# Residual stages whose last outputs are made in two column ranges, with the next norm taken range by range

## The chip, the cores and the metric

The kernel runs on one core of a Trainium2 chip. The metric is the device time of one execution, in microseconds (us). Shorter is better. The engines are named as in the profile: PE (TensorE), DVE (VectorE), ACT (ScalarE), POOL (GpSimd) and SP (SyncE, which here only issues DMAs).

## What is computed

A two-layer decoder trunk in float32 over 1024 prompt rows and 8 x 8 sample rows that share all weights. Cut to the stages that the change touches:

```
for l in range(DEPTH):                                    # DEPTH = 2, D_MODEL = 1024
    hn = modnorm(x, norm_mix_g[l], sh1, sc1)
    out = rglru_block(hn) if l == 0 else attention(hn)    # each ends in an output projection
    x = x + (1 + g1) * out
    hn = modnorm(x, norm_ffn_g[l], sh2, sc2)              # x * rsqrt(mean(x^2)) * gain + shift
    out = (gelu(g) * v) @ w_down                          # g, v = conv(hn @ w_up), D_FF = 3072
    x = x + (1 + g2) * out
    if l == 0: k, v, log f = modnorm(x, ...) @ kv_w
y = rmsnorm(x) * final_norm_g
```

## The kernel before, in words

**Layout.** The residual stream X lies transposed in SBUF: 8 tiles (k = 0 to 7) of 128 channels by T = 1090 columns, of which 1024 are prompt rows, 2 are padding and 64 are sample rows. An *output* is one such tile of a product. PE makes it in three pieces of 342, 342 and 406 columns (`PIECES`), each in a PSUM bank of its own. There are two PSUM slots of three banks, s = 0 and 1; `ready0/1` say that a slot holds an output, `free0/1` that it has been read.

**Precision.** Every operand is split into a high and a low part, and each product is three: high x high, low x high, high x low (`job`). HH and HL are the parts of the normed activations, AH and AL those of the FFN's hidden ones, YH and YL, OH and OL those that go into the output projections. A matmul loads its own 128 x 128 weights.

**Weights.** They come as *units* of 128 x 1024 numbers, 512 KB each, in a fixed stream. SP fetches a unit into WRAW[u] (u = 0, 1 in turn) once the unit two before it has been split; POOL splits it into WH[u] and WL[u] (L604: WH = WRAW + 0; L607: WL = WRAW - WH) once the former user of that buffer has been reported: by ACT (`used_act`), by DVE at the moment when it turns to the output (`used_dve`), or by PE (`used_pe`). In the output projection of layer 0 a unit holds half an output's weights (5 of 10 contraction tiles), in that of layer 1 a whole output's, in a down projection the four contraction tiles of two outputs.

**The residual stage.** For each output DVE does XS = PSUM x gate for the samples (L1590), X += gate x PSUM for the prompt (L1592) and X += XS (L1595); ACT squares the tile into SQ (L1125); DVE adds the squares into ACC (L1518).

**The norm.** `sums` on PE adds ACC and the last two SQ over the partitions; `rms` on DVE and `roots` on ACT turn that into reciprocal roots in SV; `spread` on PE brings them to all partitions; ACT copies them to RS (L1137). Then, tile by tile, DVE makes TN = X x gain x RS (L1540, L1547), ACT makes HH = TN + shift (L1150, L1155), and DVE makes HL = TN + shift - HH (L1563). `two_units` on PE is the first pair of outputs that reads them: it takes tile 0 in pieces as they come, and works on both outputs together for tiles 0 to 4 and then finishes output 0 and output 1 in turn. At that time POOL has long split both of its units.

This happens at five places. Four of them follow a residual stage: the norm behind layer 0's output projection, the one behind layer 0's last down projection (it feeds the key/value products, where a product with the forget weights LFH, LFL comes third), the one behind layer 1's output projection, and the final one, which feeds no product: DVE scales the eight tiles and ACT issues the stores of y.

**The last down projection** of a layer (`last_down`) must wait for the last of the 24 hidden tiles. It therefore multiplies three of four contraction tiles of its first unit before it waits for AL.

## Time and profile before

| | |
|---|---|
| median of 3 runs (lowest to highest) | 3160.69 us (3159.98 to 3162.97) |
| the profiled execution: its own time, its span | 3157.55 us, 3156.1 us |
| PE busy, share of the span | 3003.4 us, 95% |
| DVE busy | 1391.6 us, 44% |
| ACT busy | 870.6 us, 28% |
| POOL busy | 1132.0 us, 36% |
| mean granted TensorE clock | 0.981 of full |
| read from HBM | 253.00 MB |

A matmul of the profile is shown with its modelled end, which overlaps the next one's start; the pace is therefore read from the distance of starts. In a timeline row the number in brackets is how long the engine stood idle before it, and what ended that.

### The profile page before, as it was taken

How to read it: one execution, taken by the hardware profiler on the slowest of the kernel's cores; microseconds unless marked ns; L12 is line 12 of the kernel's file. 1: busy time of each engine (PE TensorE's matmuls, PEld its weight loads, DVE VectorE, ACT ScalarE, POOL GpSimd, SP SyncE). 2: the span in 40 equal slices, each digit the busy share in tenths (PEclk: the TensorE clock that was granted, in tenths of full speed). 3: DMA queues.
4: the chain of work that ended last, by engine and by line, in shares of the span. 5: the costliest groups of instructions: out<-in, count | busy, mean ns of one | idle time of the engine just before them, and what ended most of it. 6: DMA issues, size and time to landing. Idle time of an engine off the chain costs nothing.

```text
span 3156.1 us, 48823 instructions
## 1 busy us (share of the span) xinstructions
PE 3003.4 (95%) x19182; PEld 2809.9 (89%) x19182; DVE 1391.6 (44%) x2011; ACT 870.6 (28%) x1464; POOL 1132.0 (36%) x569
## 2 busy tenths in 40 slices
PE   6999999899999999998999899889899999999996
PEld 4878789899999999997999867658899999999996
DVE  6454672543434444445103266542543434344445
ACT  3233440341212212123212155541341212121122
POOL 1322236333333333333333255533333333333331
PEclk8999999999999999999999899999999999999998
DMA  6666222111111111111534464673111111111111
GB/s 224 248 217 237 76 89 70 53 40 47 40 47 41 45 46 40 46 41 42 166 140 167 138 146 99 181 313 145 40 47 42 45 46 40 47 40 47 40 47 69
DMA packets 100217, 294.60 MB, mean 93 GB/s; under 512 B 15008, under 2 KB 16416, under 8 KB 99856
## 3 DMA queue, kind: packets, MB, share of 16 engines
q1 hardware_dynamic: 86368, 243.53, 23.2%
q10 hardware_dynamic: 13744, 49.61, 4.5%
q8 instruction: 73, 1.20, 0.2%
q14 instruction: 32, 0.26, 0.0%
HBM read 253.00 MB, written 40.10 MB: 93 GB/s over the span
## 4 chain that ended last, share of the span: by engine, by line
PE 44%; issue 28%; POOL 9%; DVE 2%; ACT 2%; DMA 1%; SPq 0%; POOLq 0%; ACTq 0%; DVEq 0%
PE PS L675 35%; POOL WH L604 5%; POOL WL L607 4%; PE PS L983 2%; PE PS L966 2%; PE PS L950 1%; PE PS L951 1%; PE PS L693 1%; ACT PX L1411 1%; DMA KB<-in_cache_k 0%; PE PS L1029 0%; PE PS L997 0%; DVE X L2036 0%; DMA Q<-logs 0%; PE PS L952 0%
## 5 line engine op out<-in xcount | busy, mean ns | idle before, releaser
L604 POOL TENSOR_TENSOR WH<-WRAW,ZERO 128x1024 fp32r<-128x1024 f32 x212 | 413.6, 1951 | 1783.5 <-ACTq L1116 1267.1
L675 PE MATMUL PS<-HH,WH 128*128 128x342 f32 (+1 forms) x3120 | 692.5, 330 | 8.2 <-ACT YG L1204 3.1
L675 PE MATMUL PS<-HL,WH 128*128 128x342 f32 (+1 forms) x3120 | 692.1, 330 | 0.0
L675 PE MATMUL PS<-HH,WL 128*128 128x342 f32 (+1 forms) x3120 | 690.0, 329 | 0.0
L675 PEld LDWEIGHTS PS<-HH,WH 128*128 128x128 f32 x3120 | 551.2, 189 | 16.8 <-issue 13.9
L607 POOL TENSOR_TENSOR WL<-WRAW,WH 128x1024 fp32r<-128x1024 f32 x212 | 550.5, 2597 | 16.7
L675 PEld LDWEIGHTS PS<-HH,WL 128*128 128x128 f32 x3120 | 554.0, 189 | 1.6
L675 PEld LDWEIGHTS PS<-HL,WH 128*128 128x128 f32 x3120 | 554.8, 189 | 0.2
L1809 DVE SCALAR_TENSOR_TENSOR FC<-FU,FCW,FC 128x1026 f32<-128x1026 f32 x96 | 239.9, 2499 | 572.6 <-ACT FC L1263 572.6
L675 PE MATMUL PS<-AH,WH 128*128 128x342 f32 (+1 forms) x1152 | 256.2, 331 | 7.1 <-DVE AL L1827 4.9
L675 PE MATMUL PS<-AH,WL 128*128 128x342 f32 (+1 forms) x1152 | 254.9, 329 | 0.0
L1258 ACT ACTIVATE FU<-PS 128x1026 f32<-128x1026 f32 x96 | 98.7, 1028 | 565.6 <-PE PS L675 564.4
L675 PE MATMUL PS<-AL,WH 128*128 128x342 f32 (+1 forms) x1152 | 254.6, 329 | 0.0
L1590 DVE TENSOR_TENSOR XS<-PS,MOD 128x64 f32<-128x64 f32 x112 | 25.1, 224 | 488.9 <-PE PS L675 487.1
L1267 ACT ACTIVATE AH<-FC 128x1090 f32 (+1 forms) x48 | 53.7, 1118 | 660.3 <-DVE FC L1825 660.3
L675 PEld LDWEIGHTS PS<-AH,WH 128*128 128x128 f32 x1152 | 204.2, 189 | 9.4 <-DVE AL L1827 5.6
L675 PEld LDWEIGHTS PS<-AH,WL 128*128 128x128 f32 x1152 | 204.9, 189 | 0.9
L675 PEld LDWEIGHTS PS<-AL,WH 128*128 128x128 f32 x1152 | 204.7, 189 | 0.3
L1592 DVE SCALAR_TENSOR_TENSOR X<-PS,MOD,X 128x1026 f32 (+1 forms) x112 | 143.8, 1284 | 0.4 <-issue 0.3
L1817 DVE SCALAR_TENSOR_TENSOR FC<-FU,FCW,FC 128x1026 f32<-128x1026 f32 x96 | 127.8, 1331 | 0.0
L1125 ACT ACTIVATE SQ<-X 128x1090 f32 x40 | 44.5, 1116 | 288.1 <-DVE X L1595 276.0
L1925 DVE TENSOR_REDUCE NEGM<-PS 128x1 f32<-128x896 f32 (+7 forms) x128 | 96.6, 755 | 47.3 <-PE PS L952 46.1
(267 smaller groups left out, 3572.8 us busy)
## 6 DMA issues: line engine op xcount, KB each, us to landing
WRAW<-in_wstream SPq DMA_DIRECT2D x212, 512.0 KB, 3.5
MS<-in_mod_w SPq DMA_DIRECT2D x96, 512.0 KB, 6.9
KB<-in_cache_k SPq DMA_DIRECT2D x32, 512.0 KB, 8.4
VB<-in_cache_v SPq DMA_DIRECT2D x32, 512.0 KB, 8.5
...
out_kv<-STG ACTq DMA_DIRECT2D x16, 545.0 KB, 3.1
MU<-in_mod_w SPq DMA_DIRECT2D x16, 512.0 KB, 13.3
```

Source lines behind the costliest of these rows:

```text
L604: pool.tensor_tensor(WH[:, u, :], WRAW[:, u, :], ZERO[:].broadcast_to([P, UNIT]), ALU.add).then_inc(hi.sem, 1)
L607: pool.tensor_tensor(WL[:, u, :], WRAW[:, u, :], WH[:, u, :].bitcast(F32), ALU.subtract).then_inc(S["split_done"], 1)
L675: mm = pe.matmul(PS[:, o:o + hi - lo], lhs(n), rhs[:, k, lo:hi], start=first and n == 0 and m == 0, stop=last and n == len(kts) - 1 and m ...
L966: mm = pe.transpose(PS[:, o + n * P:o + (n + 1) * P], tile[:, w_ + kt * P:w_ + (kt + 1) * P], ID[:])
L983: mm = pe.matmul(PS[rows, o + c:o + end], VS[p % 2][:, kt, rows], PT[:, e, st % RING, c:end], start=(i == 0 and c == lo), stop=True, skip_ ...
L1125: act.activation(SQ[:, u, :], X[:, i * 2 + u, :], ACT.Square).then_inc(S["act_sq"], 1)
L1258: act.activation(three(FU[:, s, 2:2 + S0]), prompt(s), ACT.Copy)
L1267: act.activation(AH[:, c, :], FC[:, 0, :], ACT.Copy).then_inc(S["f_hi"], 1)
L1592: STT(three(X[:, k, 0:S0]), prompt(s), MOD[:, gate + k, 0:1], three(X[:, k, 0:S0]), ALU.mult, ALU.add).then_inc(free[s], 1)
L1809: STT(FC[:, s, 0:S0], FU[:, s, 1:1 + S0], FCW[:, idx, 1:2], FC[:, s, 0:S0], ALU.mult, ALU.add)\
L1817: STT(FC[:, s, 0:S0], FU[:, s, 0:S0], FCW[:, idx, 0:1], FC[:, s, 0:S0], ALU.mult, ALU.add)
L1925: dve.tensor_reduce(NEGM[:, t % 16:t % 16 + 1], PS[:, 1024 * e:1024 * e + (qt + 1) * P], AX_X, ALU.max, negate=True).then_inc(S["max_done" ...
```

## The change

The columns are cut at 684 into a *first range* (pieces 1 and 2) and a *second range* (piece 3: 342 prompt columns and the 64 samples). In the two output projections the last 4 outputs, in the last down projections all 8, are made in the first range and then, with their weights fetched and split again, in the second. While PE makes the second range, the norm of the first is carried out; `tail_order` writes the order of DVE and ACT out by hand.

```diff
+CUT = 2 * PC
+FIRST, SECOND = (0, CUT), (CUT, T)
+ALL, HEAD, TAIL = (0, 1, 2), (0, 1), (2,)
+WA, WB = CUT // 4, 102
+SPLIT_OUT, SPLIT_FFN = 4, KT
+OUT_STREAM = U_OUT + 2 * SPLIT_OUT
+EXTRA_FFN = KT // 2
+def lag(split):
+    return 2 if split == KT else 1
+def tail_order(split, final=False):
+    if final:
+        first = [("f", k) for k in range(KT)]
+        second = [("F", k) for k in range(KT)]
+    else:
+        first = [("t", 0)] + [x for k in range(1, KT) for x in (("t", k), ("l", k - 1))] + [("l", KT - 1)]
+        second = [("samples", 0), ("T", 0), ("T", 1), ("low_samples", 0), ("L", 0)]
+        second += [x for k in range(2, KT) for x in (("T", k), ("L", k - 1))] + [("L", KT - 1)]
+    order, each = [("res", 0), ("var", 0), ("newton", 0)], 1 if split == KT else 3
+    for i in range(1, split):
+        order.append(("res", i))
+        if i >= lag(split):
+            order, first = order + first[:each], first[each:]
+    order += first[:3] + [("var", 1)] + first[3:4] + [("newton", 1)] + first[4:]
+    return order + second
...
+        half_unit = RH * P
+        order = [("AA", RT), ("PPDD", OUT_STREAM // 4 - 1, half_unit), ("PP", 1, half_unit), ("DD", 1), ("AA", GC),
+                 (group, NG - 1), ("DD", KT // 4 + EXTRA_FFN // 2), "logs", ("AA", KT),
+                 ("AA", KT // 2 - 1), None, ("AA", 1), ("DD", (KT + SPLIT_OUT) // 2), ("AA", GC), (group, NG - 1),
+                 ("DD", KT // 4 + EXTRA_FFN // 2 - 1)]
...
+        def second_range(split, outputs):
+            for i, _ in enumerate(outputs):
+                if i == 0:
+                    first_sums(split)
+                if i == lag(split):
+                    first_spread()
+                if i >= lag(split):
+                    second_sum(split, i - lag(split))
+        def first_pair(split):
...
+            for u in range(2):
+                pe.wait_ge(split_.sem, split_.next())
+                pe.wait_ge(free[u].sem, free[u].next())
+            for k in range(KT + 1):
+                if k < KT:
+                    pe.wait_ge(hh.sem, hh.next())
+                    highs(k, HEAD)
+                if k:
+                    pe.wait_ge(hn.sem, hn.next())
+                    lows(k - 1, HEAD)
+                if k == 1:
+                    for i in range(split - lag(split), split):
+                        second_sum(split, i)
+                if k == 4:
+                    second_spread()
+            pe.wait_ge(his.sem, his.next())
...
-            last_down()
+            last_first_range()
+            second_range(SPLIT_FFN, last_second_range())
...
+        def residual_second(s, k, gate, per_unit):
+            got(s)
+            if s == 1 or per_unit == 1:
+                dve.sem_inc(S["used_dve"], 1)
+            TT(req(XS[:, s, :]), req(sample(s)), bc_t(MOD[:, gate + k, 1:NV]), ALU.mult)\
+              .then_inc(me.sem, 1)
+            STT(X[:, k, CUT:S0], prompt(s)[:, 2, :], MOD[:, gate + k, 0:1], X[:, k, CUT:S0],
+                ALU.mult, ALU.add).then_inc(free[s], 1)
+            dve.wait_ge(me.sem, me.next())
+            TT(X[:, k, S0:T], X[:, k, S0:T], XS[:, s, :], ALU.add).then_inc(S["x_done"], 1)
...
+                elif what in ("t", "T"):
+                    a, b = (0, CUT) if what == "t" else (CUT, S0)
+                    STT(HS[:, k, a:b], X[:, k, a:b], MOD[:, sc + k, 0:1], RS[:, a:b], ALU.mult, ALU.mult)\
+                        .then_inc(S["dve_tn"], 1)
+                elif what in ("l", "L"):
+                    a, b = (0, CUT) if what == "l" else (CUT, S0)
+                    dve.wait_ge(hi.sem, hi.next())
+                    STT(HL[:, k, a:b], HS[:, k, a:b], MOD[:, sh + k, 0:1], HH[:, k, a:b].bitcast(F32),
+                        ALU.add, ALU.subtract).then_inc(los.sem, 1)
```

In the output projection of layer 0 POOL now splits 640 of a unit's 1024 columns, the ones that hold weights; SP still fetches the whole unit. `last_first_range` is `last_down` with `cs=HEAD`. In the final norm the stores of y go out per tile and range.

The order on DVE from the sixth to the last output of layer 0's last down projection on. Before, where HL and HH are still to come, the rows are (X, XS, ACC, SQ, SV, TN as above; a row's bracket is what it waits for):

```order
L1595 TENSOR_TENSOR X<-X,XS 128x64 [waits dve_self]
L1518 TENSOR_TENSOR ACC<-ACC,SQ 128x1090 [waits act_sq]
L1590 TENSOR_TENSOR XS<-PS,MOD 128x64 [waits dve_acc,ready1]
L1592 SCALAR_TENSOR_TENSOR X<-PS,MOD,X 128x1026
L1595 TENSOR_TENSOR X<-X,XS 128x64 [waits dve_self]
L1528 TENSOR_SCALAR SV<-PS 128x273 [waits x_done,ready0]
L1531 SCALAR_TENSOR_TENSOR SV<-SV 128x273 [waits rs_root,dve_var]
```

Of the change, the same engine in the second range, from the sixth output (`ready1`) to the last; HS takes the place of TN:

```order
L2029 TENSOR_TENSOR XS<-PS,MOD 128x64 [waits ready1]
L2031 SCALAR_TENSOR_TENSOR X<-PS,MOD,X 128x342
L2034 TENSOR_TENSOR X<-X,XS 128x64 [waits dve_self]
L2085 SCALAR_TENSOR_TENSOR HS<-X,MOD,RS 128x684
L2029 TENSOR_TENSOR XS<-PS,MOD 128x64 [waits ready0]
L2031 SCALAR_TENSOR_TENSOR X<-PS,MOD,X 128x342
L2034 TENSOR_TENSOR X<-X,XS 128x64 [waits dve_self]
L2090 SCALAR_TENSOR_TENSOR HL<-HS,MOD,HH 128x684 [waits act_hi]
L2029 TENSOR_TENSOR XS<-PS,MOD 128x64 [waits ready1]
L2031 SCALAR_TENSOR_TENSOR X<-PS,MOD,X 128x342
L2034 TENSOR_TENSOR X<-X,XS 128x64 [waits dve_self]
L2085 SCALAR_TENSOR_TENSOR HS<-X,MOD,RS 128x684
```

The norm's tiles now stand between the outputs' residuals, so that an output's XS row, at which the weight buffer is reported as used, stands behind them.

The order on PE at the first pair behind the same stage. Before, the first product of the normed tiles waits for a quarter of tile 0 and one unit:

```order
L762 MATMUL PS<-SV,ONES 128x273 [waits rs_rows]
L762 MATMUL PS<-SV,ONES 128x273 x3
L693 MATMUL PS<-HH,WH 128x342 [waits hi_part,split_done]
L693 MATMUL PS<-HH,WL 128x342
L693 MATMUL PS<-HH,WH 128x342 [waits hi_part]
```

Of the change, the end of the second range (L742), and the first product, which waits for both units and both slots; the sums of the last two outputs come behind tile 0's low part:

```order
L742 MATMUL PS<-AL,WH 128x406
L742 MATMUL PS<-AH,WL 128x406
L862 MATMUL PS<-SQ,ONES 32x102 [waits act_sq]
L862 MATMUL PS<-SQ,ONES 32x102 x3
L892 MATMUL PS<-HH,WH 128x342 [waits free1,split_done,act_hi,free0]
...
L900 MATMUL PS<-HL,WH 128x342 [waits dve_lo]
L900 MATMUL PS<-HL,WH 128x342 x3
L862 MATMUL PS<-SQ,ONES 32x102 [waits act_sq]
```

Where one `job` waited for a piece of HH and one split, everything now waits for two splits. The end of the same pair, its last second-range matmuls, with the forget weights behind:

```order
L900 MATMUL PS<-HL,WH 128x406
L892 MATMUL PS<-HH,WH 128x406
L892 MATMUL PS<-HH,WL 128x406
L900 MATMUL PS<-HL,WH 128x406
L1094 MATMUL PS<-HH,LFH 16x342 [waits free0,lf_w_split]
```

Output 0 is complete nine of these matmuls before output 1 (tiles 5 to 7 of output 1 come last); before, it was 27 matmuls, of all three pieces.

## Rows read from the trace of the kernel before

**Rows 1.** The page: busy time of PE and its weight loads

```profile
PE 3003.4 (95%) x19182; PEld 2809.9 (89%) x19182; DVE 1391.6 (44%) x2011; ACT 870.6 (28%) x1464; POOL 1132.0 (36%) x569
```

**Rows 2.** Timeline of PE, norm behind layer 0's output projection

```profile
571.47 0.67 PE L749 MATMUL PS<-ACC,ONES 128*32 128x273 f32 x8
...
609.80 0.42 PE L675 MATMUL PS<-HH,WH 128*128 128x342 f32 x1
```

**Rows 3.** Timeline of PE, last down projection of layer 0 and behind

```profile
1404.97 0.66 PE L675 MATMUL PS<-AH,WH 128*128 128x342 f32 x3
1405.47 0.66 PE L675 MATMUL PS<-AL,WH 128*128 128x342 f32 x3
...
1416.65 0.77 PE L675 MATMUL PS<-AH,WH 128*128 128x342 f32 x3 [2.47 <-DVE AL L1827]
1420.09 0.74 PE L675 MATMUL PS<-AH,WH 128*128 128x342 f32 x3 [0.20 <-DVE X L1592]
...
1457.39 0.66 PE L675 MATMUL PS<-AH,WL 128*128 128x342 f32 x3
...
1497.49 0.66 PE L911 MATMUL PS<-HH,LFH 128*16 128x342 f32 x3
```

**Rows 4.** Windows at layer 0's output norm: stretch, length, busy times, granted clock, DMA share

```profile
582.00:586.00 4.00, 3.63 (x11) 2.96 (x12) 3.74 (x7) 2.27 (x5) 0.00 (x0) 0.50 0.00 0
...
587.00:590.00 3.00, 2.73 (x16) 2.41 (x14) 2.96 (x4) 0.92 (x1) 0.00 (x0) 1.00 0.00 0
```

**Rows 5.** Timeline of PE, single matmuls of the third piece

```profile
587.08 0.35 PE L693 MATMUL PS<-HH,WH 128*128 128x406 f32 x1
587.27 0.35 PE L693 MATMUL PS<-HH,WL 128*128 128x406 f32 x1
```

**Rows 6.** Timeline of POOL, two splits in layer 0's last down

```profile
1447.20 1.89 POOL L604 TENSOR_TENSOR WH<-WRAW,ZERO 128x1024 fp32r<-128x1024 f32 x1 [7.27 <-DVEq L1589]
1449.17 3.47 POOL L607 TENSOR_TENSOR WL<-WRAW,WH 128x1024 fp32r<-128x1024 f32 x1
...
1461.50 2.35 POOL L607 TENSOR_TENSOR WL<-WRAW,WH 128x1024 fp32r<-128x1024 f32 x1
```

**Rows 7.** Timeline of POOL, a split beside DVE's taps

```profile
2282.87 2.70 POOL L604 TENSOR_TENSOR WH<-WRAW,ZERO 128x1024 fp32r<-128x1024 f32 x1
```

**Rows 8.** Timeline of DVE in the same microseconds

```profile
2282.46 1.36 DVE L1809 SCALAR_TENSOR_TENSOR FC<-FU,FCW,FC 128x1026 f32<-128x1026 f32 x1 [5.10 <-ACT FC L1263]
2283.74 1.91 DVE L1811 SCALAR_TENSOR_TENSOR FC<-FU,FCW,FC 128x64 f32<-128x64 f32 x1
```

**Rows 9.** Groups by line, DVE: busy time and mean ns of one

```profile
L1592 DVE SCALAR_TENSOR_TENSOR X<-PS,MOD,X 128x1026 f32 (+1 forms) x112 | 143.8, 1284 | 0.4 <-issue 0.3
...
L1873 DVE TENSOR_TENSOR SLO<-PS,SHI 128x684 fp32r<-128x684 f32 x8 | 7.0, 871 | 67.6 <-ACTq L1323 67.6
```

**Rows 10.** DMA issues: count, size, median us to landing

```profile
WRAW<-in_wstream SPq DMA_DIRECT2D x212, 512.0 KB, 3.5
...
out_yT<-X ACTq DMA_DIRECT2D x8, 545.0 KB, 4.0
```

**Rows 11.** Timeline of ACT behind the pair of layer 0's FFN

```profile
605.29 1.28 ACT L1258 ACT_TABLE_LOAD   x1 [2.44 <-PE PS L693]
...
608.81 0.41 ACT L1263 ACTIVATE FC<-PS,FCW 128x64 f32<-128x64 f32 x1
```

**Rows 12.** Timeline of POOL at the same place

```profile
607.27 2.40 POOL L607 TENSOR_TENSOR WL<-WRAW,WH 128x1024 fp32r<-128x1024 f32 x1
```

**Rows 13.** Timeline of PE around layer 1's output projection's norm

```profile
2243.99 0.66 PE L675 MATMUL PS<-OH,WL 128*128 128x342 f32 x3
...
2282.86 0.76 PE L675 MATMUL PS<-HH,WH 128*128 128x342 f32 x3
```

**Rows 14.** Timeline of PE, second unit of layer 1's last down

```profile
3093.16 0.74 PE L675 MATMUL PS<-AH,WH 128*128 128x342 f32 x3 [0.20 <-DVE X L1592]
```

**Rows 15.** Timeline of DVE at the end of the kernel

```profile
3141.30 10.21 DVE L2036 SCALAR_TENSOR_TENSOR X<-X,NGAIN,RS 128x1090 f32<-128x1090 f32 x8 [2.79 <-ACT RS L1137]
```

More of the change, by code:

```diff
@@ L416, in three, with two, stats @@
         return ap.rearrange("p (b x) -> p b x", b=3)
+    def two(ap):
+        return ap.rearrange("p (b x) -> p b x", b=2)
+    def stats(part):
+        return [SVN[:, n, WA * part:WA * part + (WB if part else WA)] for n in range(3)]
     def prompt(slot, rows=P):
@@ L1090, in _, with attended @@
         pe.wait_ge(S["o_ready"], KT)
-        proj(OH, OL, KT // 2)
-        norm()
+        proj(OH, OL, (KT - SPLIT_OUT) // 2)
+        def attended(cs):
+            for n in range(SPLIT_OUT):
+                u = n % 2
+                pe.wait_ge(split.sem, split.next())
+                pe.wait_ge(free[u].sem, free[u].next())
+                job(u, tiles(WH, u), tiles(WL, u), OH, OL, range(KT), cs=cs).then_inc(ready[u], 1)
+                yield u
+        for _ in attended(HEAD):
+            pass
+        second_range(SPLIT_OUT, attended(TAIL))
+        first_pair(SPLIT_OUT)
         ffn()
-        norm()
+        for i in range(SPLIT_FFN - lag(SPLIT_FFN), SPLIT_FFN):
+            second_sum(SPLIT_FFN, i)
+        second_spread()
     @block.scalar
@@ L1244, in _ @@
         for s in range(2):
-            ready[s].next(KT // 2)
+            ready[s].next((KT + SPLIT_OUT) // 2)
         act_rdy = Count(S["act_ready"])
@@ L1283, in ffn @@
                     chunk(g * GC + c + (GC + 1), c + 1)
-            down()
+            for s in range(2):
+                ready[s].next(KT // 2 + SPLIT_FFN // 2)
             x_done.next((NG - 1) * KT)
-            squares(x_done)
+            first_squares(SPLIT_FFN)
             act.dma_start(O["fst"][layer], FST[:]).then_inc(S["ffn_out"], 16)
+            tail(5 if layer else 2, SPLIT_FFN, outputs=layer == 1)
             act.wait_ge(stores.sem, stores.next(16))
-        squares(x_done)
         ffn(0)
-        norm(2)
         out = [Count(S[f"kv_out{n}"]) for n in range(2)]
@@ new lines, in first_residuals @@
+        def first_residuals(gate, split, per_unit):
+            chain(dve.memset(ACC[:], 0.0))
+            for k in range(KT):
+                if k < KT - split:
+                    residual(k % 2, k, gate, per_unit)
+                else:
+                    residual_first(k % 2, k, gate, per_unit)
+                if 0 < k < KT - 1:
+                    end = T if k - 1 < KT - split else CUT
+                    dve.wait_ge(sq.sem, sq.next())
+                    TT(ACC[:, 0:end], ACC[:, 0:end], SQ[:, (k - 1) % 2, 0:end], ALU.add).then_inc(accs.sem, 1)
+                    dve.wait_ge(accs.sem, accs.next())
+            sq.next(2 + split)
+            accs.next(2 + split)
+            xdone.next(KT)
@@ L1844, in ffn @@
             dve.wait_ge(S["act_ready"], FT * (layer + 1) + 1)
-            last_residuals(gate, 2)
-            dve.wait_ge(xdone.sem, xdone.next(NG * KT))
+            xdone.next((NG - 1) * KT)
+            first_residuals(gate, SPLIT_FFN, 2)
+            tail(5 if layer else 2, gate, SPLIT_FFN, 2, outputs=layer == 1)
         ffn(0)
-        norm(2)
         def forget_logs():
```

309 lines of the change are left out of this document (233 added, 76 removed).

## The prediction

> **What bounds the kernel now.** The page's busy times come first: PE is busy for 95% of the span and no other engine for half of it [rows 1]. So only two things can move the time: PE's own work, and the places where PE stands. The waits and the timeline of PE show those at the norms. Behind layer 0's output projection the sums start at 571.47 and the third unit's product at 609.80 [rows 2]. The pair of outputs between them is 144 matmuls, 24.1 us at PE's pace of three in 0.50 us [rows 3]; so the place costs 609.80 - 571.4 - 24.1 = 14.3 us. A part of that is the clock: the windows show it at half (1.2 GHz) until about 586, 4 us into the pair, and at full behind [rows 4]; 4 us at half pace lose 2 us. Behind layer 0's last down the last products start at 1457.39 and end half a microsecond later, and the forget product starts at 1497.49 [rows 3]: 39.6 - 24.1 = 15.5 us lost. One more loss there is the 2.47 us for AL [rows 3].
>
> **PE's work.** The number of matmuls and columns stays as it is, each matmul loads its own weights anyway, and a piece of 406 takes 0.185 us alone [rows 5], 342 so (0.50 - 0.185) / 2 = 0.158. Added are small sums, 0.3 to 1 us each, mostly in PE's idle time. Passing over the outputs twice costs PE nothing. It costs 8 + 4 + 4 + 4 = 20 more units (8 of them for half outputs): 20 fetches of 512 KB on SP's queue, where nothing else stands behind them, and 12 x 4.3 + 8 x 2.8 = 74 us on POOL. Both have room over the span, POOL being busy for 36% [rows 1], but not at the norms, where they come in a row.
>
> **POOL.** A unit takes 1.89 + 0.08 + 2.35 = 4.3 us to split when DVE is quiet, and 5.4 when DVE adds squares meanwhile (3.47 for WL) [rows 6]. The cause shows in the taps: WH takes 2.70, as its start lies 0.9 us inside a DVE operation with two SBUF inputs that ends at 2283.82 [rows 7, 8], and DVE's next one, of 64 columns, takes 1.91 and ends with WH [rows 8]. The two do not run together; each waits until the other's instruction is over. The residual from PSUM (L1592) keeps 1.28 [rows 9]. The new HS and HL operations have two SBUF inputs, and 684 columns take 0.87 in the nearest row [rows 9]. The Trainium skill (GPSIMD Engine Reference, Key points) says that GpSimd shares its SBUF interfaces with VectorE and contends with instructions that have two SBUF inputs; it gives no price. Read as both going on at a slower pace, it would take about half of the 10 us that exclusion costs below, and the whole sum would be +13, an estimate by that page; the sum here goes by the rows, which show full exclusion.
>
> **Layer 0's last down, step by step** (t = 0 where the second unit starts, 1420.09). F = first-range units, S = second-range, N = the pair behind.
> - The first unit's three tiles before AL are 0.63 of the work: 9.05 us shrink to 5.7. AL comes no earlier, so PE waits 5.8 us instead of 2.47, and the 3.3 us of products come later. After the idle time of rows 2 the clock was at half; I take 2 us for that (bounds 0 and 2).
> - F is 48 x 0.158 = 7.6 us, plus 0.5 for a free slot; the last ends at 23.8. DVE reports it used after a residual (0.87), an add (0.87) and handshakes, at 25.3.
> - S is 24 x 0.185 = 4.4 us on PE: POOL's bare 4.3 just keeps up, and has five splits to do in a row (S1, S2, S3, N0, N1). Between them it waits for DVE to reach the odd output's XS row, behind an HS or HL that itself waited for POOL. Following both queues in turn (a residual is 0.2 + 0.44 from PSUM and 0.15 with two SBUF inputs, HS and HL are 0.87, a split 4.4 with its handshakes): S1 25.3 to 29.7. Newton's three operations, ready at 29.0, wait for its WL; then comes the residual of output 1, and S0's buffer is free at 30.9: S2 31.0 to 35.5. DVE's X += XS of output 1 waits until 33.0, that of output 2 until 35.5, HS of tile 0 ends at 36.5, and only then comes output 3's XS: S3 36.7 to 41.2. HS of tile 1 waits until 41.2; output 4's residual, HL of tile 0 and output 5 follow: N0 44.0 to 48.5. HS of tile 2 waits until 48.5; output 6, HL of tile 1, output 7: N1 51.3 to 55.8.
> - PE's second range ends at 48.2. `first_pair` waits for both units: PE stands 7.7 us, resumes at half clock (2 us), and makes the pair in 24.1 + 1.0 for sums.
> - From 1416.65: 2 + 2.5 + 55.9 + 25.1 + 2 = 87.5 us, against 80.8 before [rows 3]: **+6.7**. Without exclusion N1 ends at 52.4: +3.2.
>
> **The third product.** Before, the pair's output 0 is complete 4.5 us before output 1 (27 matmuls), just time for ACT's evacuation (605.29 to 609.22) [rows 11] and POOL's split, which ends at 609.67 [rows 12]; PE goes on at 609.80. Now output 0 is complete only 9 x 0.185 = 1.7 us before. ACT's 3.9 and POOL's 4.4 us run side by side, so the split ends 0.1 + 4.4 - 1.7 = 2.8 us after the pair, 2.9 against the 0 of before: **+2.9** behind each output projection, +2.6 at the forget product (its slot must be read), 8.4 together. Nothing fills it: the queue behind is this one product.
>
> **Layer 0's output projection.** Tail: 8 half units of 15 x 0.185 = 2.8 us on PE; a split is 0.625 x 4.3 + handshakes = 2.9 and the fetch 3.5 [rows 10] still a whole unit; a buffer's fetch and split in turn are 6.4 us per two half units, against PE's 5.6. From the end of the first range: PE's tail ends at 27.2 (22.2 of work), the third residual comes at 23.8, so N0, a whole unit, is split from 24.4 to 28.9 (an X += XS is let in between its two halves). DVE's HS then waits until 28.9, and HS, HL, HS stand ahead of the last residual (ready at 26.8): N1 31.7 to 36.2. PE stands 9 us. Then the pair with sums and clock, 24.9 + 2: 36.3 + 26.9 = 63.2, against 22.2 + 38.4 before [rows 2]: **+2.6** (without exclusion -0.5).
>
> **Layer 1's output projection.** Tail 4 x 4.4 on PE; splits of the tail units T start at 0.3, 4.8 and 10.5 (each when the output two before is taken), of N0 at 17.8 (the third residual stands behind HS, HS, HL, and these behind T3's WL, which ends at 15.0), and of N1 at 25.0, again behind HS, HL, HS: 29.4. PE is done at 21.9 and stands 7.6 us. 29.5 + 24.9 + 2 = 56.4 against 17.8 + 38.5 [rows 13]: **0** (without exclusion -3.7).
>
> **The end.** From the second unit's start 3093.16 [rows 14] to the span's end before: 62.9. After: PE ends at 47.8 (no N units); residual, square, sums to 49.9; DVE finishes the first range's tiles at 51.4; root and newton 53.4, spread and RS 55.6, eight tiles of 406 columns 59.6 (before 10.21 for whole ones [rows 15]), store 2.5 (4.0 for whole tiles [rows 10]): 62.3. With the first unit's -0.9 and the 2 us of clock: **+0.5**.
>
> **Sum.** 6.7 + 8.4 + 2.6 + 0 + 0.5 = +18.2 on the profiled execution's 3157.55: 3175.8; its median lies 3.1 higher: **3179**.
>
> **Rivals.** (1) *The second range covers the norm* (faster). If both units are split when PE gets there, the pair starts at 48.2, 27.2 and 21.9, without the clock's loss: 7.7 + 2, 9 + 2, 7.6 + 2 less, and the late third product alone stays: 18.2 - 30 = -12, 3149. It decides at a split of about 3 us, or at a PE that starts with unit 0 alone; against it stand rows 6 and the wait. (2) *No exclusion between DVE and POOL for these operations, no clock loss behind AL*: 18.2 - 3.5 - 3.1 - 3.7 - 4 = +4, 3165; this is the low bound of my own case. (3) *The fetch becomes the bound*: landings of 5 us instead of 3.5 in bursts beside stores give 1.5 us on some eight units: +12 more, 3190. (4) *No effect*: gains of the covered norm equal the losses.
>
> **Chances.** My forecast with its bounds (3163 to 3190) 0.63; (3) 0.07; (1) 0.12; (2) and (4), which end near the start, 0.18. A change under 0.2% (6.3 us) can't be told from none here. Slower 0.72, same 0.15, faster 0.13. The range 3156 to 3192 leaves out the covered norm and little else.
>
> **What would show it.** At the three norms between stages: PE idle 7 to 9 us before L892 with the releaser POOL WL; then 2.5 to 3 us before the third product; about 5.8 us before AL with half clock behind; WL or HS stretched wherever they meet. It would be wrong if PE idle before L892 were under 2 us, if HS and WL overlapped at their bare lengths, or if the third product followed at once.

## The result, and the profile after

The changed kernel takes 3176.18 us (median of 5, 3175.72 to 3180.71), the kernel before 3160.69 (median of 5, 3159.98 to 3163.07): a ratio of 1.0051, 95% interval 1.004 to 1.0062. It is slower by about 15.5 us, more than the 0.2% that can be told from none. The profiled execution has a span of 3174.7 us; the forecast was 3179.

The page of the changed kernel, busy times:

```profile
PE 3019.7 (95%) x19422; PEld 2822.4 (89%) x19422; DVE 1438.3 (45%) x2098; ACT 881.8 (28%) x1523; POOL 1186.9 (37%) x609
```

PE is busy for 16.3 us more than in [rows 1], though its columns of weights times data are the same but for small sums. Some 6 us of it are those sums and spreads of the norms, cut into more and smaller matmuls (23.6 us in all against 17.4); matmuls at half clock, which count as busy, are a part of the rest. Its timeline, the rows at which it stood longest at the places of the change:

```profile
586.44 0.91 PE L892 MATMUL PS<-HH,WH 128*128 128x342 f32 x2 [7.65 <-POOL WL L670]
616.54 0.76 PE L742 MATMUL PS<-HH,WH 128*128 128x342 f32 x3 [2.91 <-POOL WL L670]
...
1424.91 0.94 PE L742 MATMUL PS<-AH,WH 128*128 128x342 f32 x2 [5.58 <-DVE AL L2141]
1472.55 0.45 PE L742 MATMUL PS<-AH,WH 128*128 128x406 f32 x1 [1.45 <-POOL WL L670]
1483.75 0.91 PE L892 MATMUL PS<-HH,WH 128*128 128x342 f32 x2 [5.21 <-POOL WL L670]
1513.83 0.65 PE L1094 MATMUL PS<-HH,LFH 128*16 128x342 f32 x3 [2.57 <-DVE SLO L2189]
...
2270.67 0.91 PE L892 MATMUL PS<-HH,WH 128*128 128x342 f32 x2 [6.76 <-POOL WL L670]
2301.64 0.76 PE L742 MATMUL PS<-HH,WH 128*128 128x342 f32 x3 [2.91 <-POOL WL L670]
...
3108.48 0.94 PE L742 MATMUL PS<-AH,WH 128*128 128x342 f32 x2 [5.59 <-DVE AL L2141]
3166.26 0.77 PE L871 MATMUL PS<-SVN,ONES 1*128 1x102 f32 x8 [3.26 <-DVE SVN L2082]
```

At the three norms between stages the norm's own waits (2 to 3 us each for squares, roots and HH before) are gone; the final norm keeps one of 3.26. In their place PE stands at L892 for WL of the pair's second unit, N1, and then for the third product, and longer for AL. The same points in all kernels cut the program into five pieces. They are the first row of the third product in layer 0 (A), the row behind AL (B), the forget product (C), the third product in layer 1 (D), the row behind AL there (E), and the span's end. Lengths in us:

| kernel | start to A | A to B | B to C | C to D | D to E | E to end |
|---|---|---|---|---|---|---|
| before | 609.80 | 806.85 | 80.84 | 785.37 | 806.85 | 66.4 |
| changed | 616.54 | 808.37 | 88.92 | 787.81 | 806.84 | 66.2 |
| difference | +6.7 | +1.5 | +8.1 | +2.4 | 0.0 | -0.2 |
| e1 unit 0 first | 616.29 | 808.38 | 88.96 | 789.48 | 808.34 | 66.6 |
| e2 output 0 first | 614.18 | 806.84 | 86.91 | 787.89 | 806.87 | 66.8 |
| e3 bare residuals | 617.09 | 808.37 | 91.32 | 789.56 | 808.38 | 69.3 |
| e4 filled AL | 615.92 | 808.38 | 86.59 | 793.75 | 806.86 | 65.8 |
| e5 PE reports | 615.63 | 808.35 | 92.55 | 788.34 | 808.39 | 70.6 |
| e6 half splits | 616.04 | 808.35 | 82.39 | 789.08 | 808.35 | 64.4 |
| e7 short tiles | 616.60 | 808.38 | 87.44 | 788.87 | 806.84 | 66.2 |
| e8 samples in PSUM | 616.85 | 808.37 | 86.10 | 792.54 | 808.36 | 65.1 |
| e9 WH by ACT | 616.08 | 809.46 | 88.39 | 788.56 | 806.88 | 64.8 |
| c1 (e2, e4) | 615.58 | 806.84 | 86.85 | 791.61 | 806.84 | 64.6 |
| c2 (e2, e4, e8, e9) | 613.74 | 806.86 | 84.05 | 790.97 | 806.89 | 63.5 |
| c3 (c2, PE reports) | 614.64 | 806.83 | 83.19 | 788.68 | 806.83 | 64.3 |

The piece C to D holds the attention, which the change does not touch, and then layer 1's output projection. The projection's first row parts the two, before and changed:

```profile
2148.18 0.76 PE L675 MATMUL PS<-OH,WH 128*128 128x342 f32 x3 [1.99 <-DVE OL L2012]
```

```profile
2162.78 0.76 PE L742 MATMUL PS<-OH,WH 128*128 128x342 f32 x3 [2.00 <-DVE OL L2326]
```

From C to that row it took 650.69 us before and 648.95 in the changed kernel, 1.7 less; from there to D 134.68 and 138.86, 4.2 more. So the +2.4 hides a larger loss.

The differences add up to 18.6 us, the difference of the two spans (3174.7 - 3156.1). That is 3.1 more than that of the medians: the profiled execution of before lay 3.1 under its median, that of the changed kernel lies on its own.

The windows of the changed kernel behind four of the waits (stretch, length, busy times of PE, its weight loads, DVE, ACT and POOL, granted clock, DMA share, GB/s):

```profile
1483.70:1487.70 4.00, 3.95 (x14) 3.98 (x15) 3.66 (x4) 2.23 (x3) 1.17 (x2) 0.50 0.48 131
...
616.50:620.50 4.00, 3.96 (x16) 3.95 (x17) 4.00 (x5) 3.31 (x6) 3.92 (x2) 0.65 0.43 131
...
1424.90:1428.90 4.00, 3.99 (x14) 4.00 (x15) 1.95 (x3) 0.68 (x1) 0.07 (x1) 0.50 0.00 0
...
2301.60:2305.60 4.00, 3.96 (x24) 3.97 (x25) 4.00 (x5) 3.32 (x6) 3.92 (x2) 1.00 0.41 135
```

Behind 5.2 and 5.6 us of standing the clock is at 1.2 GHz (0.50) for 4 us, which is 2 us lost each time; behind the 2.91 us at A it was partly so (0.65). That is the 1.5 us between A and B. Behind the same 2.91 us at D it stayed at full (1.00), and D to E is not longer.

What makes N1 late stands in POOL's timeline of the changed kernel at layer 0's last down, splits S3, N0 and N1 (WH, then WL):

```profile
1466.79 2.57 POOL L667 TENSOR_TENSOR WH<-WRAW,ZERO 128x1024 fp32r<-128x1024 f32 x1 [1.62 <-DVEq L2028]
1469.44 3.06 POOL L670 TENSOR_TENSOR WL<-WRAW,WH 128x1024 fp32r<-128x1024 f32 x1
1472.46 1.88 POOL L667 TENSOR_TENSOR WH<-WRAW,ZERO 128x1024 fp32r<-128x1024 f32 x1
1474.42 2.89 POOL L670 TENSOR_TENSOR WL<-WRAW,WH 128x1024 fp32r<-128x1024 f32 x1
1478.52 1.89 POOL L667 TENSOR_TENSOR WH<-WRAW,ZERO 128x1024 fp32r<-128x1024 f32 x1 [1.21 <-DVEq L2028]
1480.50 3.04 POOL L670 TENSOR_TENSOR WL<-WRAW,WH 128x1024 fp32r<-128x1024 f32 x1
```

DVE's timeline of the same kernel in between:

```profile
1472.50 2.57 DVE L2090 SCALAR_TENSOR_TENSOR HL<-HS,MOD,HH 128x684 fp32r<-128x684 f32 x1
...
1475.61 1.78 DVE L2034 TENSOR_TENSOR X<-X,XS 128x64 f32<-128x64 f32 x1
...
1478.78 1.72 DVE L2034 TENSOR_TENSOR X<-X,XS 128x64 f32<-128x64 f32 x1
```

An add of 64 columns (0.21 alone) takes 1.8 us and ends where WL ends, and WL takes 2.9 to 3.1 instead of 2.35 where an HS or HL of DVE is let in before it. The forecast's exclusion is there. N1 ends at 1483.54 (1480.50 + 3.04), and PE goes on at 1483.75.

### The profile page after: what moved, and what is told of

Its sections match the earlier page's. It is cut to its first block, busy times and chain, and to the rows that moved or that the text cites. A ratio compares the mean times of both kernels' runs of the same rounds, so it can differ in the third digit from the quotient of the medians.

```text
span 3174.7 us, 49524 instructions
## 1 busy us (share of the span) xinstructions
PE 3019.7 (95%) x19422; PEld 2822.4 (89%) x19422; DVE 1438.3 (45%) x2098; ACT 881.8 (28%) x1523; POOL 1186.9 (37%) x609
## 4 chain that ended last, share of the span: by engine, by line
issue 49%; POOL 18%; PE 13%; DMA 2%; ACT 1%; DVE 1%; SPq 0%; POOLq 0%; ACTq 0%; DVEq 0%
POOL WH L667 11%; POOL WL L670 8%; PE PS L742 6%; PE PS L1166 2%; PE PS L1149 2%; DMA WRAW<-in_wstream 2%; PE PS L1133 1%; PE PS L1134 1%; ACT PX L1660 1%; DMA KB<-in_cache_k 0%; PE PS L1180 0%; PE PS L1212 0%; DMA Q<-logs 0%; PE PS L1135 0%; DVE X L2100 0%
## 5 line engine op out<-in xcount | busy, mean ns | idle before, releaser
L667 POOL TENSOR_TENSOR WH<-WRAW,ZERO 128x1024 fp32r<-128x1024 f32 (+1 forms) x232 | 441.7, 1904 | 1770.8 <-ACTq L1313 1257.9
L742 PE MATMUL PS<-HH,WH 128*128 128x342 f32 (+1 forms) x3120 | 692.9, 330 | 13.8 <-POOL WL L670 6.2
L742 PE MATMUL PS<-HL,WH 128*128 128x342 f32 (+1 forms) x3120 | 692.5, 330 | 0.0
L742 PE MATMUL PS<-HH,WL 128*128 128x342 f32 (+1 forms) x3120 | 690.7, 330 | 0.0
L670 POOL TENSOR_TENSOR WL<-WRAW,WH 128x1024 fp32r<-128x1024 f32 (+1 forms) x232 | 577.1, 2487 | 18.2
L742 PEld LDWEIGHTS PS<-HH,WH 128*128 128x128 f32 x3120 | 551.8, 189 | 22.4 <-issue 13.0
L742 PEld LDWEIGHTS PS<-HH,WL 128*128 128x128 f32 x3120 | 554.6, 189 | 1.6
L742 PEld LDWEIGHTS PS<-HL,WH 128*128 128x128 f32 x3120 | 555.2, 189 | 0.2
L742 PE MATMUL PS<-AH,WH 128*128 128x342 f32 (+1 forms) x1152 | 269.9, 334 | 17.0 <-DVE AL L2141 11.2
L742 PE MATMUL PS<-AH,WL 128*128 128x342 f32 (+1 forms) x1152 | 266.6, 331 | 0.0
L742 PE MATMUL PS<-AL,WH 128*128 128x342 f32 (+1 forms) x1152 | 266.4, 331 | 0.0
L742 PEld LDWEIGHTS PS<-AH,WH 128*128 128x128 f32 x1152 | 206.2, 190 | 22.2 <-DVE AL L2141 11.7
L742 PEld LDWEIGHTS PS<-AH,WL 128*128 128x128 f32 x1152 | 206.3, 190 | 0.8
L742 PEld LDWEIGHTS PS<-AL,WH 128*128 128x128 f32 x1152 | 206.5, 190 | 0.3
L1364 ACT ACTIVATE SQ<-X 128x684 f32<-128x684 f32 (+2 forms) x56 | 40.6, 726 | 276.9 <-DVEq L2022 113.1
L1510 ACT ACTIVATE FC<-PS,FCW 128x1026 f32<-128x1026 f32 x96 | 116.4, 1212 | 0.0
```

The costliest lines, as they stand in the source:

```text
L667: pool.tensor_tensor(WH[:, u, 0:width], WRAW[:, u, 0:width], ZERO[:].broadcast_to([P, width]), ALU.add).then_inc(hi.sem, 1)
L670: pool.tensor_tensor(WL[:, u, 0:width], WRAW[:, u, 0:width], WH[:, u, 0:width].bitcast(F32), ALU.subtract).then_inc(S["split_done"], 1)
L742: mm = pe.matmul(PS[:, o:o + hi - lo], lhs(n), rhs[:, k, lo:hi], start=first and n == 0 and m == 0, stop=last and n == len(kts) - 1 and m ...
L1364: act.activation(SQ[:, k % 2, a:b], X[:, k, a:b], ACT.Square).then_inc(S["act_sq"], 1)
L1510: act.activation(three(FC[:, s, 0:S0]), prompt(s), ACT.Identity, **par)
```

## The experiments

Their medians stand beside some of before on the same chip (3160.9 to 3161.5). Against each other, totals tell little under 3 us, since the piece from C to D varies by itself; so they are read from the table's pieces.

**e1: the pair starts with unit 0 alone.**

```diff
             for u in range(2):
-                pe.wait_ge(split_.sem, split_.next())
                 pe.wait_ge(free[u].sem, free[u].next())
+            pe.wait_ge(split_.sem, split_.next())
-                    highs(k, HEAD)
+                    highs(k, HEAD, (0,))
...
-                    lows(k - 1, HEAD)
+                    lows(k - 1, HEAD, (0,))
...
+            pe.wait_ge(split_.sem, split_.next())
+            for k in range(KT):
+                highs(k, HEAD, (1,))
+                lows(k, HEAD, (1,))
```

> The pair behind a norm waits for unit 0's split only, makes all of unit 0's first range (48 matmuls of 342 columns, 7.6 us), and then waits for unit 1's split. My theory (PE stands for the split of N1, which POOL ends 4.3 to 7 us behind that of N0): the waits before L892 of the changed kernel (0.91, 5.21 and 6.76 us at the three norms) fall below 1.5 us each, and a wait of under 1 us for N1 stands behind unit 0's half; the clock's fall behind them goes too, so 5 + 6 us less at two places, some 10 to 14 in all: 3162 to 3166. Rival (the norm's own chain is late as well): the new first wait ends with ACT's HH or DVE's HS and HL, which feed unit 0 alone at 1.9 us a tile where it needs 0.95: PE then waits 0.5 to 1 us at every tile and 3 us at most are won: 3173 or more.

3179.7 us (ratio 1.0061, 1.0044 to 1.0078). The wait before the pair fell from 5.21 to 3.52, and from the row behind AL to the pair it took 56.96 us instead of 58.84; but from the pair to C 32.00 instead of 30.08. PE's timeline of e1 in the pair:

```profile
1481.63 0.91 PE L892 MATMUL PS<-HH,WH 128*128 128x342 f32 x2 [3.52 <-issue]
...
1493.06 0.58 PE L892 MATMUL PS<-HH,WH 128*128 128x342 f32 x2 [0.48 <-ACT HH L1400]
```

My theory missed and the rival holds: the earlier start was given back within the pair, in which PE now waits twice for HH (0.78 us together), as unit 0 alone is faster than its tiles. The 3.52 left are the slots: this edit still waits for the last residual, which DVE ends at 1481.54, 0.09 us ahead of the pair. So WL of N1 is not the only thing late; the tiles, made by the same DVE, are late by nearly as much.

**e2: output 0 first in the pair's second range.**

```diff
-            for k in range(SHARED + 1):
-                if k < SHARED:
-                    pe.wait_ge(hh.sem, hh.next())
-                    highs(k, TAIL)
-                if k:
-                    pe.wait_ge(hn.sem, hn.next())
-                    lows(k - 1, TAIL)
             for u in range(2):
-                for k in range(SHARED, KT):
+                for k in range(KT):
```

> In the pair behind a norm the second range of unit 0 is made whole before that of unit 1, so output 0 is complete 24 x 0.185 = 4.4 us before output 1 instead of 1.7. My theory of the third product: its wait (2.91, 2.57 and 2.91 us behind the three pairs) falls to 0.2 to 0.5, and the window behind the first of them stays at full clock (0.63 now), so 8 to 10 us less: 3166 to 3168. Rival: in the short tiles of 64 and 342 columns ACT or DVE is what PE waits for (nothing of unit 1 to fill with), and the 2.7 us come back as waits inside the second range of unit 0: no change, 3176.

3174.01 us (1.0044, 1.0027 to 1.006). PE's timeline of e2 at A, and behind the forget product:

```profile
614.18 0.76 PE L742 MATMUL PS<-HH,WH 128*128 128x342 f32 x3 [0.18 <-POOL WL L670]
...
1521.56 0.77 PE L742 MATMUL PS<-HH,WH 128*128 128x342 f32 x3 [1.56 <-DVE LZ L2162]
```

The wait of 2.91 is 0.18; 2.4 us won up to A, 1.5 from A to B (the clock stays at 1.00 behind it), 2.0 from B to C. From layer 1's pair to D it took 29.07 us instead of 30.97, but C to that pair took 2.0 more. These make 7.8 us of the 8 to 10 that were expected. The theory of the third product holds, and at A the clock's part too.

**e3: no tiles between the second range's residuals.**

```diff
         order.append(("res", i))
-        if i >= lag(split):
-            order, first = order + first[:each], first[each:]
```

> DVE's HS and HL operations for the first range are all put behind the last residual; between the second range's residuals nothing but the residuals stands in DVE's queue. Theory A (the splits of N0 and N1 start late because DVE's reports stand behind HS and HL): the waits before L892 behind the two projections and the first last down (7.65, 5.21, 6.76 us) fall by 2 to 3 us each, and the pair keeps pace with tiles that come every 1.75 us: 3170 to 3173. Theory B (the tiles of the first range set the pair's end, as the run with unit 0 first suggests, where the pair started 2 us sooner and took 2 us longer): tile 0 only comes some 3 us after the last residual, and no tile is ready ahead, so each place ends 1 to 3 us later than in the changed kernel: 3178 to 3184.

3184.38 us (1.0067, 1.005 to 1.0084): theory B. POOL's splits are bare (N1 ends at 1480.63), yet the pair starts at 1482.40 on HH and takes 34.38 us to C. DVE's timeline and PE's of e3:

```profile
1488.88 0.27 DVE L2071 TENSOR_SCALAR SVN<-PS 128x102 f32<-128x102 f32 x1 [5.50 <-PE PS L860]
```

```profile
1490.94 0.59 PE L890 MATMUL PS<-HH,WH 128*128 128x342 f32 x2 [2.12 <-ACT HH L1394]
```

With no tile in hand, DVE stands 5.50 us for the second range's sums, which PE makes within the pair behind tile 1.

**e4: redundant products before AL** (the third piece of the first unit's first three tiles, into banks overwritten later).

```diff
+                            if v == 0 and part[0] == 0:
+                                job(s, lambda n: WH[:, u, at_ + n * P:at_ + (n + 1) * P],
+                                    lambda n: WL[:, u, at_ + n * P:at_ + (n + 1) * P], AH, AL, part, cs=TAIL)
```

> Before the wait for the last AL in both layers PE also makes the third column range of the first unit's first three tiles, twice 9 matmuls of 406 columns (3.3 us), into banks that are overwritten later; so this work is redundant, and the output does not change. It fills the wait of 5.58 us for AL. AL comes when it came (DVE and ACT are ahead of it), so by time alone nothing changes. If the clock's fall behind the wait is what I took it for (2 us at each layer, window at 0.50 behind), the wait is again near 2.5 us, the windows behind it are at 0.9 or more, and 1 to 4 us are won: 3172 to 3175. Rival: the clock falls behind a wait of 2.5 us as well, or AL comes later by the fill, and the time stays or rises by up to 3 us.

3176.23 us (1.0047, 1.003 to 1.0063). PE's timeline of e4, then its window:

```profile
1424.30 0.58 PE L742 MATMUL PS<-AH,WH 128*128 128x342 f32 x2 [2.55 <-DVE AL L2144]
```

```profile
1424.30:1428.30 4.00, 3.69 (x22) 3.43 (x23) 3.03 (x4) 1.04 (x2) 1.39 (x1) 1.00 0.00 0
```

AL is no later, the wait is 2.55, the clock stays at 1.00 (0.50 without the fill), and the stretch to the pair shrinks by 1.8 us: the clock's term is right at 2. At layer 1 it is 0.4. The total hides it, as C to D took 5.9 more.

**e5: PE reports a unit as used.**

```diff
...
+                        if s:
+                            pe.matmul(PS[0:32, 4000:4001], ONES[:, 0:32], ONES[:, 0:1], start=True, stop=True,
+                                      skip_group_check=True).then_inc(S["used_pe"], 1)
...
-            if s == 1 or per_unit == 1:
+            if per_unit == 1:
```

> In the second range of the last downs PE itself reports a unit as used (a matmul of one column behind it, under 0.2 us), where DVE reported it when it reached the odd output's residual. My theory (POOL's splits S2, S3, N0 and N1 start late because DVE's queue stands behind HS and HL, and those behind POOL): each of the four starts 0.5 to 2 us sooner, N1 ends 3 to 5 us sooner, and the wait of 5.21 us before the pair behind layer 0's last down falls to 1 to 3; 2 to 4 us less there and some 1 us at the end: 3171 to 3174. Rival (POOL is busy without a break anyway, by its own 4.3 to 5.5 us a unit): N1 ends where it did, under 1 us is won, 3175 to 3177.

3184.38 us (1.0072, 1.0055 to 1.0089), a miss: 3.6 us more from B to C and 4.4 at the end. S2's split starts 0.73 us behind S1's instead of 1.88, and now DVE's three operations of Newton's step fall under it. DVE's timeline of e5 and PE's wait:

```profile
1458.90 1.81 DVE L2083 SCALAR_TENSOR_TENSOR SVN<-SVN 128x171 f32<-128x171 f32 x1 [0.69 <-ACT SVN L1396]
1460.74 2.39 DVE L2084 TENSOR_TENSOR SVN<-SVN 128x171 f32<-128x171 f32 x1
```

```profile
1463.56 0.95 PE L851 MATMUL PS<-SVN,ONES 1*128 1x171 f32 x8 [2.59 <-DVE SVN L2085]
```

0.34 us each became 1.81 and 2.39, and PE stood 2.59 us for the roots. Neither theory had this: an earlier split isn't free where its port partner is on the path.

**e6: POOL splits half of the columns of the last four units** (and of two at the end); the rest of WH and WL is left out.

```diff
-                 (group, NG - 1), ("DD", KT // 4 + EXTRA_FFN // 2), "logs", ("AA", KT),
+                 (group, NG - 1), ("DD", KT // 4), ("DD", EXTRA_FFN // 2, UNIT // 2), "logs", ("AA", KT),
...
```

> POOL splits only half of the columns of the last four units ahead of the pair behind layer 0's last down (S2, S3, N0, N1) and of the last two at the end; the other half of WH and WL keeps old values, so this leaves work out. A split takes some 2.2 us instead of 4.3. Theory A (POOL's work in a row, with DVE excluded meanwhile, is what the last down's second range costs): the waits of 1.45 and 5.21 us become 0 and at most 2.5, DVE's X += XS and HL lose their 1.3 to 2.6 us, and from the first product behind AL to the pair it takes 53 to 55 us instead of 58.84; about 4 us less there and 1 to 2 at the end: 3170 to 3172. Theory B (the tiles of the first range bind): the pair starts sooner but takes 2 us longer than its 27.5 us, and 2 us at most are won up to the forget product.

3170.7 us (1.0026, 1.0016 to 1.0035). From AL to the pair 54.24 us instead of 58.84, from there to C 28.15 instead of 30.08, as the clock stayed at 1.00 behind a wait of 3.13: 6.5 us less from B to C, 1.8 at the end. So the second half of these splits, with the waits of DVE that it brings, costs 4.6 us there and, by the clock, 1.9 more. Theory A; but even at half the work PE stands 3.13, where at most 2.5 were expected.

**e7: HS, HH and HL of 171 columns instead of 684** behind layer 0's last down; the rest is left out.

```diff
-                    a, b = (0, CUT) if what == "t" else (CUT, S0)
+                    a, b = (0, WA if n == 2 else CUT) if what == "t" else (CUT, S0)
...
```

> Behind layer 0's last down alone, DVE's first-range HS and HL (and ACT's HH between them) cover 171 of 684 columns; the rest keeps old values, so this leaves work out. Each takes some 0.25 us instead of 0.9. If it is the time that DVE keeps the memory port that delays POOL, the WL of N0 falls from 2.89 to 2.4, N1's split begins 1 to 2 us sooner, and the wait of 5.21 us is 3 to 4. If it is POOL that keeps DVE waiting (an operation of a quarter of the length waits just as long for the end of WH or WL), the HS and HL rows there still show 1.0 to 2.5 us for 171 columns wherever a POOL operation stands, and the wait stays at 5 or so.

3175.77 us (one run). The pair's wait is 4.73, B to C 1.5 us shorter. DVE's timeline of e7, and POOL's:

```profile
1471.29 2.04 DVE L2091 SCALAR_TENSOR_TENSOR HL<-HS,MOD,HH 128x171 fp32r<-128x171 f32 x1
...
1479.11 2.48 DVE L2091 SCALAR_TENSOR_TENSOR HL<-HS,MOD,HH 128x171 fp32r<-128x171 f32 x1
```

```profile
1471.23 1.90 POOL L667 TENSOR_TENSOR WH<-WRAW,ZERO 128x1024 fp32r<-128x1024 f32 x1
1473.21 2.40 POOL L670 TENSOR_TENSOR WL<-WRAW,WH 128x1024 fp32r<-128x1024 f32 x1
```

A quarter of the columns (0.39 us alone) takes 2.04 when it starts 0.06 behind a WH, and ends 0.2 us behind it. The time is POOL's instruction's, not its own. The other direction shows too: where a short HL or HS is let in, N0's WL takes 2.40 instead of 2.89, N1's WL ends sooner, and AL to the pair takes 56.62 us, 2.2 less.

**e8: the samples' product in PSUM**, so that the add has one SBUF input.

```diff
-            TT(req(XS[:, s, :]), req(sample(s)), bc_t(MOD[:, gate + k, 1:NV]), ALU.mult)\
+            TT(req(sample(s)), req(sample(s)), bc_t(MOD[:, gate + k, 1:NV]), ALU.mult)\
...
-            TT(X[:, k, S0:T], X[:, k, S0:T], XS[:, s, :], ALU.add).then_inc(S["x_done"], 1)
+            chain(TT(X[:, k, S0:T], X[:, k, S0:T], sample(s), ALU.add))
...
```

> In the second range's residuals the product of the samples is written back to its place in PSUM, and the add reads PSUM and X, where it read XS and X, both in SBUF. Nothing else changes. The add of 64 columns took 1.3 to 2.4 us wherever POOL was busy. Theory A (an operation with two SBUF inputs and POOL's exclude each other; with one SBUF input they run together, as the residual from PSUM with its 0.56 us does): the add takes 0.2 us everywhere, WH and WL of the tail's units are stretched only by HS and HL, POOL gets its report up to 2 us sooner, and from AL to the pair of layer 0's last down it takes 56 to 57 us instead of 58.84; 1 to 3 less at each of the other three places: 3168 to 3172. Theory B (any operation of DVE waits for POOL's port, or HS and HL take the add's place in the wait): the same waits move to HS and HL, under 1 us at each place, 3175 to 3177.

3174.74 us (1.0038, 1.0024 to 1.0053). DVE's timeline of e8, and POOL's over the same microsecond:

```profile
1477.04 0.21 DVE L2034 TENSOR_TENSOR X<-X,PS 128x64 f32<-128x64 f32 x1
```

```profile
1476.36 1.89 POOL L667 TENSOR_TENSOR WH<-WRAW,ZERO 128x1024 fp32r<-128x1024 f32 x1 [0.58 <-DVEq L2028]
```

0.21 us in the middle of a WH: with one SBUF input nothing is excluded. AL to the pair took 56.17 us, 2.7 less, as theory A had it; at the projections' waits it won 0.0 and 0.2, where 1 to 3 were expected. The total shows little of it, since C to D took 4.7 more.

**e9: ACT writes WH of each tail's last units, POOL only WL.**

```diff
+            if high == "act":
+                pool.sem_inc(S["act_go"], 1)
...
+                    if k in highs:
+                        act.wait_ge(go.sem, go.next())
+                        act.activation(WH[:, u, :], WRAW[:, u, :], ACT.Copy).then_inc(S["pool_hi"], 1)
```

> For the last units split at each tail (2, 4, 4 and 2 of them at the four norms) ACT writes WH and POOL only WL. ACT is idle there for over half of the time; it takes some 1.0 to 1.3 us for 1024 columns, so a split stays about 4 us from start to end, but keeps DVE out for 2.4 us instead of 4.3. Theory A (exclusion makes the chain long): N1's split ends 2 to 4 us sooner at layer 0's last down (wait 5.21 us to 2 or 3), 1 to 3 us at the others, 3168 to 3172. Theory B (only the row of splits itself counts, DVE's stretch is hidden): as the chain per unit is as long as before, nothing is won, 3175 to 3177. Also to be seen: ACT's squares and HH stand behind its wait for POOL's word, and if they are late the time rises.

3172.02 us (1.0035, 1.0023 to 1.0048). The waits before the pairs are 6.38, 5.72 and 6.05; AL to the pair is 1.2 us shorter, the end 1.4. Between the theories, nearer to B. (Behind A the clock is at 0.50, and A to B took 2.6 us more than before.)

**c1: e2 and e4.**

> Output 0 first in the second range of the pair, and the redundant work before the last AL, together. Each by itself won at its own places: 3.5, 1.8 and 1.9 us behind the three pairs, and 1.8 + 0.6 us behind AL at layer 0 and 0.4 at the end. If they add up, the sum of the stages is 10 us less than in the changed kernel: 3166, still 5 above the kernel before. If the clock falls at other places instead (it varied by 6 us in the attention stage between kernels that are alike there), 3170 or more.

3172.11 us (1.0031, 1.002 to 1.0042). The wait before the third product is 0.18, that for AL 2.54. Up to C the gains hold in part (4.6 us), then C to D took 3.8 more, so that the total came out as in the expectation's second case.

**c2: e2, e4, e8 and e9.**

> Output 0 first in the pair's second range, the redundant products before the last AL, the samples' product in PSUM, and WH of the tail's last units by ACT, together; the result is the whole computation. If the four add up by place: behind the projections and the last down 1.8 to 3.5 us each from output 0, 2 from the fill, 4 to 6 at each of three tails from the two that shorten the exclusion: 3157 to 3163, level with the kernel before. If the pair's tiles, which DVE makes at 1.75 us each, bind as soon as POOL doesn't, a third of it is lost: 3164 to 3168.

3166.89 us (1.0015, 1.0006 to 1.0025). POOL's timeline of c2, and ACT's:

```profile
1462.84 2.41 POOL L673 TENSOR_TENSOR WL<-WRAW,WH 128x1024 fp32r<-128x1024 f32 x1 [3.23 <-ACT WH L1395]
1468.48 2.40 POOL L673 TENSOR_TENSOR WL<-WRAW,WH 128x1024 fp32r<-128x1024 f32 x1 [3.23 <-ACT WH L1395]
```

```profile
1467.36 1.04 ACT L1395 ACTIVATE WH<-WRAW 128x1024 fp32r<-128x1024 f32 x1
```

5.64 us from split to split, a ring: DVE's HL waits for WL, the report stands behind HL, ACT's WH and POOL's WL follow it. AL to the pair took 56.18 us, where the single gains (1.8, 2.7, 1.2) would leave 53.2. The total lies in the range expected for tiles that bind, but this ring, and not the tiles, is what the trace shows.

**c3: c2, and PE reports the units of all second ranges** (as in e5; ACT's WH ahead of its square).

> The four edits of the run before, and PE itself reports the units of all second ranges as used (a matmul of one column), with ACT's WH ahead of the square of the same output. In the run before, each split followed the last by 5.64 us, in a ring: WL (2.4) holds HL, the report stands behind HL, WH (1.04 on ACT) follows the report, WL follows WH. If that ring is the cause, it opens: the splits follow PE's units (4.4 to 5 us apart), N1's WL ends 1.04 + 2.4 and some handshakes behind PE's last product, and the waits before the pairs (7.54, 5.79 and 7.37 us) become 3.7 to 4.5; 2 to 3.5 less at each of three places, 3158 to 3163, level with the kernel before. Rival: as in the run in which PE reported alone, a WL that starts sooner meets Newton's three operations or the tiles, and PE waits 1 to 3 us for the row of roots: nothing is won, 3166 to 3170.

3164.42 us (11 runs; 1.0012, 1.0003 to 1.0021). PE's timeline of c3, POOL's, and ACT's:

```profile
1475.45 0.91 PE L895 MATMUL PS<-HH,WH 128*128 128x342 f32 x2 [4.10 <-POOL WL L673]
```

```profile
1472.37 2.87 POOL L673 TENSOR_TENSOR WL<-WRAW,WH 128x1024 fp32r<-128x1024 f32 x1 [2.60 <-ACT WH L1403]
```

```profile
1471.24 1.06 ACT L1403 ACTIVATE WH<-WRAW 128x1024 fp32r<-128x1024 f32 x1 [1.37 <-POOLq L668]
```

The ring is open: AL to the pair 53.98 us. PE stands from 1471.35 (1475.45 - 4.10); ACT's WH follows at once, and WL behind it. The 4.10 us are one split, and no order of the queues hides it while its buffer holds the range's last unit. At the two projections the waits stayed at 7.36 and 6.13 (7.54 and 7.37 in c2), outside the 3.7 to 4.5 that were expected, and the total is above its range. ACT's timeline of c3 at the first of them:

```profile
580.65 0.87 ACT L1411 ACTIVATE HH<-HS,MOD 128x684 fp32r<-128x684 f32 x1 [2.74 <-DVE HS L2100]
581.42 1.04 ACT L1403 ACTIVATE WH<-WRAW 128x1024 fp32r<-128x1024 f32 x1
```

N1's WH stands behind an HH that waits 2.74 us for DVE's HS, and HS for the end of N0's WL (576.79 + 3.10): the same ring, through ACT's queue. c3 is 11.8 us under the changed kernel by median and some 3.5 over the kernel before: no version of the split found here beats it.

## Why the prediction was right, and where its steps were off

The direction and the time were right (3176.18 against 3179), and so were the mechanisms: PE waits for splits that stand one behind the other with DVE's work, and then for the third product. That the sum by profiled spans agrees so closely (18.6 against 18.2) is luck: its terms are off by up to 1.5 us both ways, and an attention that was 1.7 us shorter, with no part in the change, made up for most of two that were too small.

- **Wait for AL**: 5.58 against 5.8, and 2 us of clock; e4 shows 1.8 at layer 0.
- **Layer 0's last down**, pair and forget product's wait: 8.1 against 6.7 + 2.6 = 9.3. The step "PE stands 7.7 us" was too long: 5.21, with 1.45 inside the range. The exclusion itself is shown by e7, e8 and e5. My chain let an X += XS in between WH and WL, but made the HS or HL behind it wait for WL's end. In the trace such an operation is let in at the same seam. DVE's timeline of the changed kernel between S3's WH and WL:

```profile
1468.14 1.30 DVE L2034 TENSOR_TENSOR X<-X,XS 128x64 f32<-128x64 f32 x1
1469.36 0.92 DVE L2085 SCALAR_TENSOR_TENSOR HS<-X,MOD,RS 128x684 f32<-128x684 f32 x1
```

So N0's split follows S3's without a gap, where 2.8 us were said, and N1's 1.21 us behind N0's.
- **The third product**: 2.91, 2.57 and 2.91 against 2.9, 2.6 and 2.9, shown by e2. What the term lacked is the clock behind it: 1.5 us from A to B, a missing term of the sum.
- **Layer 0's output projection**: +6.4 up to A (6.74, less the 0.33 us by which the changed kernel's first pair of the projection started later, 452.17 against 451.84), against 2.6 + 2.9 = 5.5. The wait was 7.65 where 9 was said, but PE had stood 1.34 and 0.89 us for half units before it. The 2.9 in it is shown by e2; that the rest is POOL's row of splits is read from the trace, and no run took them away there (in e9 the wait was 6.38, and A came only 0.5 us sooner).
- **Layer 1's**: +4.2 from the projection's first row to D, against 0 + 2.9, with a wait of 6.76 before the pair where 7.6 was said. Kernels without an edit there vary in this stretch (136.7 in e5 to 139.9 in e4, so +2.0 to +5.2), and one of 2.9 can't be told from it. **The end**: -0.2 against +0.5.
- **The signs**: of the three waits before L892, forecast at 7 to 9 us, one was inside (7.65) and two below (5.21, 6.76), all far above the 2 us that would have refuted it.
- **The median**: the 3.1 us added for it were not there in the changed kernel; without them the sum gives 3175.8, and they are what 3179 is too high.
- **Rival 1** (the norm covered, 3149) priced the pair's wait as if nothing stood behind it. e1 and e3 show that the tiles are late by nearly as much: removing the wait returns little until DVE's tiles come sooner too. Its claim that a PE that starts with unit 0 alone decides it falls with e1.
- **Rival 2** (no exclusion): against it stand e7 and e8. **Rival 3** (the fetch): the page gives 3.5 us to landing, as in [rows 10], and it isn't the bound, but it has a part in the tail of half units, where POOL waited for it, here and 0.89 us before N0. **Rival 4** (no effect) falls with the time. POOL's row:

```profile
564.71 1.25 POOL L667 TENSOR_TENSOR WH<-WRAW,ZERO 128x640 fp32r<-128x640 f32 x1 [2.45 <-DMA WRAW<-in_wstream]
```

The Trainium skill (GPSIMD Engine Reference, Key points), where it says that GpSimd contends with VectorE's instructions that have two SBUF inputs, agrees with e8's 0.21; read as a slower pace for both, it does not: e7's 2.04 us for 0.39 us of work is a wait for the end of the other's instruction.

Still open: why the clock fell behind the wait of 2.91 us at A, and neither behind the same wait at D nor behind e6's 3.13.
